# Nine seven-product quads in each column pair instead of eight, and both latents kept in DRAM during them

## The edit

The tuple `SEVEN` gets a ninth quad, and its members move: each pair now has nine seven-product quads and seven direct ones. The tables `t_hi` and `t_lo` grow by a ninth entry, which takes the place of the raw buffer `R_D`; that buffer moves onto the latent keys `kva_hi` and `kva_lo`, which are stored to DRAM ahead of it and loaded again behind the last user of the buffer. The first half of `qa_sb` is stored sooner, the second half as before behind the copy from PSUM. In the first pair VectorE's `quad_sums(2)` goes behind `quad_low(1)` and that copy. The buffers that wait for the end of the first section are those of quads 3 and 4, not 2 and 3; quad 2's waits for the store of the latent keys.

```diff
-SEVEN = (2, 4, 5, 7, 9, 11, 13, 14)
+SEVEN = (2, 4, 5, 7, 8, 10, 11, 13, 14)
-QA_RAW = RAWS - 1
+KVA_RAW, QA_RAW = 2, RAWS - 1
-T_STEPS = (("qa0", 5), ("qa0", 8), ("qa0", 11), ("qa0", 14), ("kva0", 4), ("kva0", 8), ("kva0", 12), ("kva1", 12))
+T_STEPS = (("qa0", 5), ("qa0", 8), ("qa0", 11), ("qa0", 14), ("kva0", 3), ("kva0", 6), ("kva0", 9), ("kva0", 12), ("kva1", 12))
...
-        q_raw = [... for n, at_ in enumerate((R_B, R_B + 8 * K, RINGS + 32 * K, RINGS + 40 * K, R_D, R_C + 24 * K))]
+        q_raw = [... for n, at_ in enumerate((R_B, R_B + 8 * K, R_C + 16 * K, RINGS + 32 * K, RINGS + 40 * K, R_C + 24 * K))]
...
                     if g == 0:
                         sp.wait_ge(rows_stored, 16)
-                    elif g in (2, 3):
-                        sp.wait_ge(slot_done, SEC["start"].per_slot - (2 if g == 2 else 0))
+                    elif g == KVA_RAW:
+                        sp.wait_ge(kva_stored, 32)
+                    elif g in (3, 4):
+                        sp.wait_ge(slot_done, SEC["start"].per_slot - (2 if g == 3 else 0))
                     elif g == QA_RAW:
-                        sp.wait_ge(qa_stored, 16)
+                        sp.wait_ge(qa_stored, 32)
...
                         if s.name == "unit0" and j == 0:
                             pe.wait_ge(nT_lo, (Q_RANK + KV_RANK) // P)
+                            pe.wait_ge(kva_loaded, 32)
...
                 for g in range(NQ):
                     p, q = g // QUADS, g % QUADS
-                    sums_late = p > 0 and q == SEVEN[0] + 1
+                    sums_late = q == SEVEN[0] + 1 if p else q == 1
                     if g + 1 < NQ and is_seven(g + 1) and not sums_late:
                         quad_sums(g + 1)
                     if p and q == 2:
                         direct_out(p - 1)
                     quad_low(g)
-                    if sums_late:
+                    if g == 1:
+                        dve.wait_ge(slot_done, SEC["start"].per_slot)
+                        dve.tensor_copy(qa_sb[:, :, CW:2 * CW], acc[1][:, :, :]).then_inc(acc_free, 1)
+                    if sums_late and is_seven(g + 1):
                         quad_sums(g + 1)
                     if p and q == 0:
                         mixed_out(p - 1)
-                    if g == 1:
-                        dve.wait_ge(slot_done, SEC["start"].per_slot)
-                        dve.tensor_copy(qa_sb[:, :, CW:2 * CW], acc[1][:, :, :]).then_inc(acc_free, 1)
...
+            pool.wait_ge(acc_free, 1)
+            pool.dma_start(qa_d[:, :, 0:CW], qa_sb[:, :, 0:CW]).then_inc(qa_stored, 16)
+            pool.wait_ge(nT_lo, KV_RANK // P)
+            pool.dma_start(kva_d[:, 0, :, :], kva_hi[:, :, :].bitcast(F32)).then_inc(kva_stored, 16)
+            pool.dma_start(kva_d[:, 1, :, :], kva_lo[:, :, :].bitcast(F32)).then_inc(kva_stored, 16)
             for g in range(NQ):
                 if is_seven(g):
                     first_sum(g)
                 if g == SEVEN[0]:
                     pool.wait_ge(acc_free, 4)
-                    pool.dma_start(qa_d[:, :, :], qa_sb[:, :, :]).then_inc(qa_stored, 16)
+                    pool.dma_start(qa_d[:, :, CW:2 * CW], qa_sb[:, :, CW:2 * CW]).then_inc(qa_stored, 16)
...
-            last_user = NQ - 1 - (NQ - 1 - QA_RAW) % RAWS
-            pool.wait_ge(raw_free, last_user - last_user // QUADS)
-            pool.dma_start(qa_sb[:, :, :], qa_d[:, :, :]).then_inc(qa_loaded, 16)
+            for buffer in (KVA_RAW, QA_RAW):
+                last_user = NQ - 1 - (NQ - 1 - buffer) % RAWS
+                pool.wait_ge(raw_free, last_user - last_user // QUADS)
+                if buffer == QA_RAW:
+                    pool.dma_start(qa_sb[:, :, :], qa_d[:, :, :]).then_inc(qa_loaded, 16)
+                else:
+                    pool.dma_start(kva_hi[:, :, :].bitcast(F32), kva_d[:, 0, :, :]).then_inc(kva_loaded, 16)
+                    pool.dma_start(kva_lo[:, :, :].bitcast(F32), kva_d[:, 1, :, :]).then_inc(kva_loaded, 16)
```

More of the change, by code:

```diff
@@ L306, in program @@
     qa_d = nc.dram_tensor("latent_queries", (P, TT, Q_RANK), F32).ap()
+    kva_d = nc.dram_tensor("latent_keys", (P, 2, KV_RANK // P, SEQ), F32).ap()
     bias_rows_d = nc.dram_tensor("bias_rows", (NG * GH, PITCH), F32).ap()
@@ L315, in program @@
         R_A = RINGS + 48 * K
-        R_B = R_A + 36 * K
+        R_B = R_A + 40 * K
         R_C = R_B + 16 * K
-        R_D = R_C + 32 * K
-        SMALL = R_D + 8 * K
+        SMALL = R_C + 32 * K
         def sb(name, at_, shape, dt=F32):
@@ L336, in program @@
         t_hi = sb("t_hi", R_A, [P, len(SEVEN), 4, P], F32R)
[L337 to L341, removed]
+        t_lo = sb("t_lo", R_A + 2 * len(SEVEN) * K, [P, len(SEVEN), 4, P], F32R)
+        h_pair = sb("h_pair", R_A + 4 * len(SEVEN) * K, [P, 2, SEQ])
+        t_val = sb("t_val", R_A + (4 * len(SEVEN) + 2) * K, [P, 4, P])
+        q_raw = [sb(f"q_raw{n}", at_, [P, 4, CW]) for n, at_ in enumerate((R_B, R_B + 8 * K, R_C + 16 * K, RINGS + 32 * K, RINGS + 40 * K, R_C + 24 * K))]
+        q_low = [sb(f"q_low{n}", at_, [P, 4, CW], F32R) for n, at_ in enumerate((R_B, R_B + 8 * K, R_C + 16 * K, RINGS + 32 * K, RINGS + 40 * K, R_C + 24 * K))]
         q_hi = [sb(f"q_hi{n}", at_, [P, 7, CW], F32R) for n, at_ in enumerate((R_C, RINGS, RINGS + 14 * K))]
@@ L344, in program @@
         q_sum_low = [sb(f"q_sum_low{n}", SMALL + 3328 + n * 6 * K, [P, 3, CW], F32R) for n in range(2)]
-        c_first = sb("c_first", R_A + 32 * K, [P, 2, CW])
+        c_first = sb("c_first", R_A + 4 * len(SEVEN) * K, [P, 2, CW])
         c_sb = [c_first[:, 0, :], c_first[:, 1, :], sb("c_third", R_C + 14 * K, [P, CW]), sb("c_fourth", RINGS + 28 * K, [P, CW])]
@@ L464, in program @@
         q_loaded = [sem(f"q_loaded{n}") for n in range(RAWS)]
-        qa_stored, qa_loaded = sem("qa_stored"), sem("qa_loaded")
+        qa_stored, qa_loaded, kva_stored, kva_loaded = (sem(n) for n in ("qa_stored", "qa_loaded", "kva_stored", "kva_loaded"))
         s1_made = [sem(f"s1_made{n}") for n in range(RAWS)]
```

## What the kernel has to compute

```python
h = layer_norm(x, emb_ln_g, emb_ln_b)
for l in range(DEPTH):
    proj = h @ w_in[l]
    q_a, kv_a, dq, dk, dv, g_mla, g_dswa, r_mla, r_dswa = jnp.split(proj, IN_OFFSETS, axis=-1)
    a = mla_attention(q_a, kv_a, q_a_norm_g[l], w_q_b[l], kv_a_norm_g[l], w_kv_b[l])
    y_mla = (a * jax.nn.silu(g_mla)) @ w_o_mla[l]
    b = dilated_mixture(dq, dk, dv, rel_bias)
    y_dswa = (b * jax.nn.silu(g_dswa)) @ w_o_dswa[l]
    merged = jax.nn.sigmoid(r_mla) * y_mla + jax.nn.sigmoid(r_dswa) * y_dswa
    out = merged @ w_out[l]
    h = layer_norm(DEEPNORM_ALPHA * h + out, ln_g[l], ln_b[l])
```

## The kernel as it stood

| what | value |
| --- | --- |
| median of 3 runs | 2697.34 us (2696.78 to 2700.26) |
| the profiled execution: time, span in the trace | 2698.62 us, 2696.8 us |
| granted TensorE clock, mean over the span | 0.994 |
| TensorE matmul busy | 2652.6 us (98%) |
| VectorE busy | 1996.6 us (74%) |
| ScalarE busy | 1321.1 us (49%) |
| chain of waits that ended last | TensorE 95%, VectorE 2%, DMA 2% |
| DMA | 606.36 MB, mean 225 GB/s |

### Its profile

How to read it: one execution, slowest core, us unless ns; L and a number is a source line. 1 busy time by engine, 2 the same in 40 slices (tenths; PEclk the granted TensorE clock), 3 DMA queues, 4 the chain that set the end, 5 groups by cost and what they waited for, 6 DMA issues and landing times.

```text
span 2696.8 us, 32780 instructions
## 1 busy us (share of the span) xinstructions
PE 2652.6 (98%) x12351; PEld 2215.3 (82%) x12351; DVE 1996.6 (74%) x1913; ACT 1321.1 (49%) x1277; POOL 248.0 (9%) x349
## 2 busy tenths in 40 slices
PE   7998999999999999999999999999999999999998
PEld 5977888888888888888888889988888888888886
DVE  7757888888888888888888867775565576656557
ACT  5434555555555555555555555554444444433333
POOL 0000111011111011111011101111010100100000
PEclk9999999999999999999999999999999999999998
DMA  6667888788877888877888864357776767776765
GB/s 204 180 226 222 250 245 243 233 244 255 248 243 239 246 246 244 250 246 234 246 244 249 251 194 141 125 155 214 243 236 178 237 219 237 247 231 224 230 217 176
DMA packets 237098, 606.36 MB, mean 225 GB/s; under 512 B 17161, under 2 KB 33909, under 8 KB 236708
## 3 DMA queue, kind: packets, MB, share of 16 engines
q1 hardware_dynamic: 198992, 506.51, 57.4%
q0 software_dynamic: 36752, 95.61, 15.3%
q10 hardware_dynamic: 1224, 2.44, 0.2%
HBM read 577.16 MB, written 27.34 MB: 224 GB/s over the span
## 4 chain that ended last, share of the span: by engine, by line
PE 95%; DVE 2%; DMA 2%; issue 0%; ACT 0%; SPq 0%; DVEq 0%; ACTq 0%
PE acc L606 13%; PE acc L608 13%; PE acc L607 13%; PE bank L626 4%; PE bank L630 4%; PE bank L631 4%; PE acc L631 4%; PE acc L626 4%; PE acc L630 4%; PE acc L665 2%; PE acc L669 2%; PE acc L668 2%; PE bank L665 2%; PE bank L668 2%; PE acc L614 2%; PE acc L613 2%
## 5 line engine op out<-in xcount | busy, mean ns | idle before, releaser
L1017 ACT ACTIVATE q_hi<-q_raw 128x2048 fp32r<-128x2048 f32 x272 | 522.0, 1920 | 611.7 <-PE bank L631 187.5
L1220 DVE TENSOR_TENSOR w_lo<-w_raw,w_hi 128x1024 fp32r<-128x1024 f32 (+2 forms) x448 | 504.6, 1139 | 293.8 <-ACT w_hi L976 289.5
L1303 DVE TENSOR_TENSOR q_low<-q_raw,q_hi 128x2048 fp32r<-128x2048 f32 x272 | 620.1, 2285 | 39.4 <-ACT q_hi L1017 39.4
L976 ACT ACTIVATE w_hi<-w_raw 128x1024 fp32r<-128x1024 f32 (+2 forms) x448 | 431.6, 982 | 299.3 <-PE acc L608 256.0
L606 PE MATMUL acc<-w_hi,oper_hi 128*128 128x512 f32 (+1 forms) x1072 | 410.4, 383 | 1.6 <-DVE w_lo L1220 1.6
L608 PE MATMUL acc<-w_hi,oper_lo 128*128 128x512 f32 (+1 forms) x1072 | 405.7, 378 | 0.0
L607 PE MATMUL acc<-w_lo,oper_hi 128*128 128x512 f32 (+1 forms) x1072 | 405.3, 378 | 0.0
L1307 DVE TENSOR_TENSOR q_sum_low<-q_sum,q_hi 128x1536 fp32r<-128x1536 f32 x136 | 238.0, 1750 | 0.0
L606 PEld LDWEIGHTS acc<-w_hi,oper_hi 128*128 128x128 f32 x1072 | 201.3, 188 | 39.4 <-DVE w_lo L1220 3.0
L1823 POOL DMA_DIRECT2D q_raw<-in_w_in x136 | 117.8, 866 | 1244.9 <-DMA q_raw<-in_w_in 1244.9
L608 PEld LDWEIGHTS acc<-w_hi,oper_lo 128*128 128x128 f32 x1072 | 201.2, 188 | 37.6
(11 more groups left out here) (347 smaller groups left out, 4588.1 us busy)
## 6 DMA issues: line engine op xcount, KB each, us to landing
q_raw<-in_w_in SPq DMA_DIRECT2D x256, 1024.0 KB, 5.7
w_raw<-in_w_in SPq DMA_DIRECT2D x128, 512.0 KB, 4.6
w_raw<-in_w_out SPq DMA_DIRECT2D x128, 512.0 KB, 3.9
q_raw<-in_w_in POOLq DMA_DIRECT2D x136, 256.0 KB, 5.8
w_raw<-in_w_o_mla SPq DMA_DIRECT2D x64, 512.0 KB, 5.0
q_raw<-in_w_in SPq DMA_DIRECT2D x32, 512.0 KB, 4.8
w_raw<-in_w_o_dswa SPq DMA_DIRECT2D x32, 512.0 KB, 4.4
w_raw<-in_w_q_b SPq DMA_DIRECT2D x32, 384.0 KB, 3.6
```

The lines of the kernel that those rows point to most:

```text
L976: act.activation(w_hi[:, n % RING, 0:w], w_raw[:, n % RING, 0:w], ACT.Copy).then_inc(w_hi_ready, 1)
L1017: act.activation(q_hi[h][:, 0:4, :], q_raw[r][:, :, :], ACT.Copy).then_inc(q_hi_ready, 1)
L1220: dve.tensor_tensor(w_lo[:, n % RING, 0:w], w_raw[:, n % RING, 0:w], w_hi[:, n % RING, 0:w].bitcast(F32), ALU.subtract).then_inc(w_lo_read ...
L1303: dve.tensor_tensor(q_low[r], q_raw[r], q_hi[h][:, 0:4, :].bitcast(F32), ALU.subtract).then_inc(q_lo_ready, 1)
```

## Forecast, written ahead of the run

The prediction took TensorE's matmul time to bound the pairs; 2697 us less 11.5 us for the ninth seven-product quad and 12 us at the start of the pairs gave about 2673.5 us, range 2664 to 2684 us.

## Timing with the edit

The kernel now needs 0.71% less time.

| what | before | after |
| --- | --- | --- |
| median | 2697.25 us (2696.78 to 2700.26) | 2678.29 us (2677.67 to 2680.53), 4 runs each |
| the profiled execution: time, span in the trace | 2698.62 us, 2696.8 us | 2677.67 us, 2675.9 us |

The ratio is 0.9929, with a 95% interval of 0.9912 to 0.9946: 19.0 us faster by the medians.

The account below looks back on a forecast made before the run.

Parts of the forecast that it names:

- the fate of the second idle time: Start of the pairs: with copy and store sooner, quad 5's load and sum come sooner, taking most of the 8.7 us.
- the start of the pairs: TensorE idles 6.6 and 8.7 us there, 18 us lost with the lowered clock; 12 us of it counted as won.
- the first idle time: Start of the pairs: the 6.6 us go once quad 2's sum stands behind quad 1's low part.
- quad 4's sum ahead of quad 3's low part: First pair: quad 4's buffer waits for the first section's end, its sum before that low part; part of 6 us left.
- The 6 us allowed for stalls and clock: Start of the pairs: 6 us of stalls and lost clock were expected to stay, leaving 12 us won.
- the ninth seven-product quad: In every pair: three matmuls less, 0.68 us a pair, 11.5 us over 17 pairs.
- The step that VectorE would keep up: In the pairs: VectorE's work rises from 69 us of 81.5 to 73 of 80.8, staying under TensorE's time.
- The seven-product quads in twos: In the pairs: little VectorE slack there; late low parts costing TensorE 1.5 us a pair would give about 2699 us.
- I expect next to nothing of this to reach TensorE: In the pairs: VectorE's extra 3.66 us a pair for the ninth quad would hardly delay TensorE.
- the latent keys' store and load: Stores and reloads of 1 MB each way lie beside the matmuls and cost nothing on the path.

## Afterwards

### Why the prediction came out as it did

The forecast was 2673.5 us, a gain of 23.5 us with a range of 2664 to 2684 us; measured were 2678.29 us, a gain of 19.0. The two main causes were named rightly; the fate of the second idle time and the reason for what stayed of it were not, and two costs were left out.

**Main cause of the gain, first part: the start of the pairs.** TensorE stood idle there for 6.6 and 8.7 us, because VectorE, in its program order, made the sum of quad 2 before the low part of quad 1 and before the copy of the latent queries, and that sum had to wait for a load (4.96 us) and an accumulating DMA (7.92 us). VectorE stood idle for 11.58 us in front of it, while the high part that the low part needs was ready 8.5 us before the wait ended. With everything changed but the ninth quad the kernel took 2686.3 us, 11.8 us under the 2698.1 us of the kernel before beside it. The forecast counted 12 us here. In the profiled executions the first pair gained 13.05 us, 12.4 without its share of the ninth quad. The idle times fell from 15.2 to 5.2 us, which is 10.0 of it. The other 2.4 us go with the granted clock: before, it was down behind both idle times (0.59 from 186 to 190 us, with 11 matmuls where the steady rate gives 17.7, and 0.50 from 212.5 to 216 us), after, only behind the one of 4.97 us (0.55 from 202.4 to 206 us).

**How it was split was half right.** The forecast gave the first idle time to the order of the sum and the low part. The order alone, put into the kernel before, took 7.2 us away. But the order undone in the changed kernel cost only 4.3 us, and the first idle time came back as 1.4 us, not 6.6. There quad 2's sum was complete 3.8 us sooner than in the kernel before, and the pairs began 1.4 us later. So the parts overlap, and neither number is "the share of the order". The forecast held that the sooner copy and store would take most of the second idle time; they took 3.7 of 8.67 us, because TensorE, no longer held up before, also reached that place 6.4 us sooner. It also said that quad 4's sum ahead of quad 3's low part would leave a stall. That one is 0.25 us. The 4.97 us that stay are one quad later: quad 4's low part stands behind the sum of quad 5, which is the end of a chain of the copy of the latent queries, their store, quad 5's load into the place that this frees, and its sum. The 6 us allowed for stalls and clock were about right for a wrong reason, so that the 12 us came out was in part luck.

**Main cause, second part: the ninth seven-product quad.** Three matmuls less in each of 17 pairs, 11.5 us: the time from one pair's copy of its first product to the next pair's went from 81.60 to 80.92 us, 0.68 us less in each of 16 steps, and went back to 81.60 us with eight quads. In the whole kernel nine instead of eight brought 8.0 us (7.2 us if the gains over the kernel before are compared); 11.5 us less the two costs below (2.4 and 1.1 us) is 8.0. The step that VectorE would keep up held too: it is 89% busy in the steady stretch (268 of 300 us), and TensorE has no idle time there. The seven-product quads in twos cost nothing that the trace shows.

**The larger cost that was left out: the ninth table.** "I expect next to nothing of this to reach TensorE" was said of VectorE's work in the pairs, 3.66 us each, and held there. The ninth quad's other work, its table in the first section, stands in no term of the forecast. There VectorE has four tables to make in the second latent chunk, one every three slots, and falls behind on the low parts of the weights: three idle times of TensorE of 0.58 us, and 27.58 us for the 183 matmuls that took 25.14. With three tables there, four slots apart, and the fourth in the next chunk, these idle times were gone and the kernel took 2676.2 us, 2.1 us less than the changed kernel, though the traces show only 0.7 us of it left behind the first pair.

**The other missing term** is 1.1 us of idle time in TensorE in the latent attention, long after the pairs, where the profile shows nothing that it waited for. It is there in the traces of all four kernels with nine seven-product quads (1.11, 1.19, 0.92 and 1.17 us, at the same matmul) and in neither of the two with eight that carry other parts of the change, nor in the kernel before. So it goes with the number of seven-product quads; nothing was tried on it, and its cause stays open.

With the two terms the forecast's 23.5 us come to 20.0 us. The spans differ by 20.9 us and the medians by 19.0; single executions spread by more than that (from 2677.7 to 2680.5 us after).

**The store.** The forecast held that the latent keys' store and load cost nothing on the path, and in the changed kernel neither lies in the chain of waits. With VectorE's order put back the store does: there the chain runs through the store of their low part (5.80 us) to quad 2's load. What it passed over is that the store of the latent queries lies on the path: stored whole behind the copy, 1 MB and not half of it, it took 7.81 us and not 5.53, and the second idle time was 7.18 us and not 4.97. The kernel took 2.3 us more by the medians, with ranges that overlap.

### What to carry to other kernels

Where one engine works in strict order, ask of every instruction whose input is still in flight what stands behind it: one early sum, for whose data VectorE waited 11.6 us, held back both a low part whose inputs were ready and the copy that released the next load, and moving it alone was worth 7.2 us. When a unit of work is added to a tuned stage, cost it also where its tables are made; in the pairs VectorE took it without holding TensorE up, and the first section paid 2.4 us. Parts of a change that shorten the same chain don't add up: alone the order gave 7.2 us, undone it cost 4.3.

### What the runs showed of the hardware

The time of one and the same transfer at the start of the pairs moves with what else is under way: the half store of the latent queries (0.5 MB) took 5.53 us in the changed kernel, 6.72 with the tables further apart, 4.82 with eight quads and 3.23 where it started 4.6 us later; a 1 MB load on these chains took between 4.96 and 11.68 us. The Trainium skill, page "DMA: Bandwidth & Descriptors", section "Issuing engines are not separate DMA queues", says that transfers started by SyncE, ScalarE or GpSimd run on the same 16 DMA engines and interleave. These traces agree: the store is issued by GpSimd and the loads by SyncE, and in the stretch from 185 to 195 us of the changed kernel the DMA share is 1.02 at 363 GB/s. With the tables further apart this chain started 2.6 us sooner, but its store and load took 2.1 us longer together, and only 0.7 us was left of the gain at the end of the first pair. Which of the other transfers slowed them was not tried apart.

The accumulating DMA of 0.25 MB is as slow as a plain load of four times its size: 5.2 to 8.3 us on the chains at the start of the pairs and 5.6 us in the median over all 153, where the 1 MB loads have 6.1.
